# Tokens of experts 1 to 7 fetched as rows by an indirect DMA and transposed, in place of products with the slot matrix

**Profiler page.** The page is one execution under the profiler, slowest core; times in us unless marked ns, Lnnn a source line. Parts: engine busy times, 40 slices in busy tenths (PEclk is TensorE's granted clock), DMA queues, the critical chain, the costliest instruction groups (busy, mean ns, idle before and its releaser), DMA issues.

```text
span 1557.0 us, 20945 instructions
## 1 busy us (share of the span) xinstructions
PE 1498.6 (96%) x7875; PEld 1259.2 (81%) x7875; DVE 1179.4 (76%) x1042; ACT 953.6 (61%) x874; POOL 14.2 (1%) x47
## 2 busy tenths in 40 slices
PE   8999999999897699999999999999999999999995
PEld 6887899998785588878878888887887887888884
DVE  6564644547565579898888888889888889888885
ACT  5444534436334377677767767776777767776774
POOL 2000000000000000000000000000000000000000
PEclk9999999999998799999999999999999999999997
DMA  9532365564420679999999999999999998998891
GB/s 299 182 122 96 131 206 162 189 204 152 145 82 28 257 268 373 357 328 374 372 312 372 371 324 364 363 344 333 390 333 333 377 368 317 373 370 286 303 359 73
DMA packets 203866, 427.88 MB, mean 275 GB/s; under 512 B 6832, under 2 KB 53936, under 8 KB 203808
## 3 DMA queue, kind: packets, MB, share of 16 engines
q1 hardware_dynamic: 202592, 423.65, 76.5%
q0 software_dynamic: 1216, 3.44, 0.9%
HBM read 426.02 MB, written 1.05 MB: 274 GB/s over the span
## 4 chain that ended last, share of the span: by engine, by line
PE 93%; DVE 4%; ACT 2%; issue 1%; DMA 0%; DVEq 0%; ACTq 0%; POOLq 0%
PE bank L1583 28%; PE bank L1585 27%; PE bank L1584 27%; PE bank L2006 2%; PE bank L2081 2%; PE bank L2007 1%; DVE wlo L936 1%; ACT whi L587 1%; PE bank L1699 1%; PE bank L1756 1%; PE bank L1598 1%; PE bank L1729 1%; PE bank L1846 0%; DVE X L1479 0%; PE bank L1700 0%
## 5 line engine op out<-in xcount | busy, mean ns | idle before, releaser
L936 DVE TENSOR_TENSOR wlo<-raw,whi 128x2048 fp32r<-128x2048 f32 x397 | 907.7, 2290 | 200.3 <-ACT whi L587 199.2
L587 ACT CAST whi<-raw 128x2048 fp32r<-128x2048 f32 x397 | 757.9, 1914 | 215.8 <-PE bank L1585 215.8
L1583 PE MATMUL bank<-whi,op_hi 128*128 128x512 f32 (+1 forms) x1176 | 445.3, 379 | 4.8 <-DVE op_lo L1271 1.8
L1585 PE MATMUL bank<-whi,op_lo 128*128 128x512 f32 (+1 forms) x1176 | 436.6, 371 | 0.0
L1584 PE MATMUL bank<-wlo,op_hi 128*128 128x512 f32 (+1 forms) x1176 | 436.5, 371 | 0.0
L1583 PEld LDWEIGHTS bank<-whi,op_hi 128*128 128x128 f32 x1176 | 223.5, 190 | 47.2 <-issue 4.0
L1585 PEld LDWEIGHTS bank<-whi,op_lo 128*128 128x128 f32 x1176 | 223.0, 190 | 38.7
L1584 PEld LDWEIGHTS bank<-wlo,op_hi 128*128 128x128 f32 x1176 | 223.5, 190 | 35.8
L1583 PE MATMUL bank<-whi,h2T_hi 128*128 128x512 f32 x544 | 215.2, 396 | 3.7 <-DVE attn L1026 2.7
L1585 PE MATMUL bank<-whi,h2T_lo 128*128 128x512 f32 x544 | 212.7, 391 | 0.0
L1584 PE MATMUL bank<-wlo,h2T_hi 128*128 128x512 f32 x544 | 212.7, 391 | 0.0
(11 more groups left out here) (281 smaller groups left out, 968.6 us busy)
## 6 DMA issues: line engine op xcount, KB each, us to landing
raw<-in_w_gate_up_moe_dram SPq DMA_DIRECT2D x223, 1024.0 KB, 7.0
raw<-in_w_down_moe_dram SPq DMA_DIRECT2D x109, 1024.0 KB, 6.9
raw<-in_w_gate_up_dense_dram SPq DMA_DIRECT2D x22, 1024.0 KB, 5.2
raw<-in_w_down_dense_dram SPq DMA_DIRECT2D x11, 1024.0 KB, 5.0
raw<-in_w_in_a_dram SPq DMA_DIRECT2D x10, 1024.0 KB, 13.5
raw<-in_w_out_dram SPq DMA_DIRECT2D x8, 1024.0 KB, 5.0
raw<-in_w_kv_shared_dram SPq DMA_DIRECT2D x6, 1024.0 KB, 5.2
raw<-in_w_mem_kv_dram SPq DMA_DIRECT2D x4, 1024.0 KB, 6.3
```

Of the source, the lines that this page charges most:

```text
L587: a.copy(whi[:, c % SPLIT, :], src).then_inc(hi_ready, 1)
L936: d.tensor_tensor(wlo[:, c % SPLIT, :], src, whi[:, c % SPLIT, :].bitcast(F32), ALU.subtract).then_inc(lo_ready, 1)
L1583: m.matmul(dst, sh, mh, start=start and i == 0, stop=False)
L1585: last = m.matmul(dst, sl, mh, start=False, stop=stop and i == n - 1)
```

**Old kernel.**

- time, median of 3 runs: 1557.16 us (1555.33 to 1557.88)
- profiled execution, its own time: 1558.88 us
- its span: 1557.0 us
- mean granted TensorE clock: 0.98 of full speed
- TensorE busy: 1498.6 us (96%)
- VectorE busy: 1179.4 us (76%)
- ScalarE busy: 953.6 us (61%)
- GpSimd busy: 14.2 us (1%)
- DMA: 427.88 MB, mean 275 GB/s
- chain that ended last: TensorE 93%, VectorE 4%, ScalarE 2%

**Computes.**

```python
def swiglu(h, w_gate_up, w_down):
    g, u = jnp.split(h @ w_gate_up, 2, axis=-1)
    return (jax.nn.silu(g) * u) @ w_down

def moe_swiglu(h, w_router, w_gate_up, w_down):
    B, S, D = h.shape                       # 1, 256, 1024
    t = h.reshape(B * S, D)
    logits = (t @ w_router).astype(jnp.float32)
    top_val, top_idx = lax.top_k(logits, TOP_K)          # 2 of 8
    gates = jax.nn.softmax(top_val, axis=-1)
    combine = jnp.sum(jax.nn.one_hot(top_idx, N_EXPERTS, dtype=jnp.float32) * gates[..., None], axis=1)
    y = jnp.zeros_like(t)
    for e in range(N_EXPERTS):
        y = y + combine[:, e:e + 1].astype(t.dtype) * swiglu(t, w_gate_up[e], w_down[e])
    return y.reshape(B, S, D)
```

**Patch.** GpSimd copies the normed tokens `hn` to DRAM once (two DMAs of 512 KB). For each expert e + 1, in step 5 of expert e, TensorE multiplies `slot_oh` with a column of token numbers and VectorE turns the result into integers; GpSimd then fetches the 128 rows by an indirect DMA into SBUF (over the first half of `hn`), and in step 6 TensorE transposes them, eight 128x128 blocks, into the two PSUM banks that the gather wrote. Expert 0 and the second pass keep the products.

```diff
--- before.py
+++ after.py
@@ -282,6 +282,11 @@
         member_bf = sb("member_bf", [P, NT, N_EXP], BF16)
         rank = sb("rank", [P, NT, N_EXP + 1])
         iota8 = sb("iota8", [P, N_EXP])
+        tok_f = sb("tok_f", [P, NT, 2])
+        tok_id = sb("tok_id", [P, NT, 2], F32R)
+        row_of = sb("row_of", [P, 1], I32)
+        hn_rows = nc.dram_tensor("hn_rows", (SEQ, D), F32).ap()
+        xg_rows = hn[:, 0, :]
         over = sb("over", [P, 2])
         over_i = sb("over_i", [P, 1], I32)
 
@@ -348,6 +353,8 @@
         ye_hi_ready, ye_lo_ready = sem("ye_hi_ready"), sem("ye_lo_ready")
         hn_hi_ready, hn_lo_ready = sem("hn_hi_ready"), sem("hn_lo_ready")
         slots_ready = sem("slots_ready")
+        hn_saved = sem("hn_saved")
+        rows_ready, rows_out, rows_in = sem("rows_ready"), sem("rows_out"), sem("rows_in")
         x_final = sem("x_final")
         out_done = sem("out_done")
         act_step, dve_step = sem("act_step"), sem("dve_step")
@@ -555,11 +562,20 @@
             pool.wait_ge(cum_ready, 1)
             g.iota(slot_no[:], pattern=[[1, SEQ]], base=0, channel_multiplier=0,
                    allow_small_or_imprecise_dtypes=True).then_inc(slots_ready, 1)
+            g.iota(tok_f[:], pattern=[[P, NT], [0, 2]], base=0, channel_multiplier=1,
+                   allow_small_or_imprecise_dtypes=True).then_inc(slots_ready, 1)
             pool.wait_ge(pv_ready, N0)
             pool.dma_start(mix_gain, mix_norm_g[1:2, :].to_broadcast([P, D])).then_inc(mix_gain_in, 16)
             load_gain(4, 16)
             load_gain(6, 22)
             load_gain(7, 28)
+            for t in range(NT):
+                pool.dma_start(hn_rows[P * t:P * (t + 1), :], hn[:, t, :]).then_inc(hn_saved, 16)
+            pool.wait_ge(hn_saved, 16 * NT)
+            for e in range(1, N_EXP):
+                pool.wait_ge(rows_out, e)
+                pool.indirect_dma_start(xg_rows, None, hn_rows,
+                                        bass.IndirectOffsetOnAxis(ap=row_of[:, 0:1], axis=0)).then_inc(rows_in, 16)
 
 
         @block.scalar
@@ -1523,6 +1539,9 @@
                         lo("G", j, 1)
                         lo("U", j, 0)
                         evac_T(j - 1)
+                        if j == 5 and ps == 0 and not final:
+                            dve.wait_ge(rows_ready, e + 1)
+                            d.tensor_copy(row_of[:], bank[2][:, 0:1]).then_inc(rows_out, 1)
                         lo("U", j, 1)
                         if j == 3 and not final:
 
@@ -1551,7 +1570,8 @@
                     add_back(N_EXP, i)
                 dve.wait_ge(x_added, ab + 4 * N_EXP)
 
-            dve.wait_ge(slots_ready, 1)
+            dve.wait_ge(slots_ready, 2)
+            d.tensor_copy(tok_id[:], tok_f[:])
             experts_dve(0)
             dve.wait_ge(route_ready, 1)
             flag = dve.value_load(over_i[0:1, 0:1], min_val=0, max_val=1)
@@ -2019,6 +2039,17 @@
                                                 slot_oh[:, t, :], slot_oh[:, t, :], t == 0, t == NT - 1)
                         last.then_inc(tb_ready, 1)
 
+                def gather_rows(e, waits):
+
+                    for i in range(2):
+                        pe.wait_ge(rows_in, 16 * e + 16)
+                        pe.wait_ge(*waits[i])
+                        b = bank[tb_bank(f"gather{i}")]
+                        for c in range(4):
+                            k = 4 * i + c
+                            last = m.transpose(b[:, P * c:P * (c + 1)], xg_rows[:, P * k:P * (k + 1)], ident[:])
+                        last.then_inc(tb_ready, 1)
+
                 def back(e):
 
                     pe.wait_ge(ye_lo_ready, 2 * (eb + e))
@@ -2086,9 +2117,17 @@
                     for j in range(MOE_STEPS):
 
                         pe.wait_ge(mul_done, hb + MOE_STEPS * e + max(j - 1, 0))
+                        if j == MOE_STEPS - 1 and ps == 0 and not final:
+                            pe.wait_ge(rows_out, e + 1)
                         up("G", j, 0)
                         if j:
                             h2_transposes(j - 1)
+                        if j == 5 and ps == 0 and not final:
+                            pe.wait_ge(oh_ready, e + 2)
+                            for t in range(NT):
+                                last = m.matmul(bank[2][:, 0:2], slot_oh[:, t, :], tok_id[:, t, :], start=t == 0,
+                                                stop=t == NT - 1)
+                            last.then_inc(rows_ready, 1)
                         up("G", j, 1)
                         up("U", j, 0)
                         if j == 0 and not first:
@@ -2099,7 +2138,9 @@
                                 last = m.transpose(bank[tb_bank("oneT")][:, P * t:P * (t + 1)],
                                                    slot_oh[:, t, :].bitcast(F32), ident[:])
                             last.then_inc(tb_ready, 1)
-                        if j == MOE_STEPS - 1 and not final:
+                        if j == MOE_STEPS - 1 and not final and ps == 0:
+                            gather_rows(e, [(h2_lo, hb + MOE_STEPS * e + 5), (h2_lo, hb + MOE_STEPS * e + 6)])
+                        elif j == MOE_STEPS - 1 and not final:
                             gather([[(oh_ready, ob + e + 2), (h2_lo, hb + MOE_STEPS * e + 5)],
                                     [(h2_lo, hb + MOE_STEPS * e + 6)]])
                         if j:
```

**Forecast.** TensorE was taken to set the pace in the expert stage. Per expert 3.52 - 0.70 - 0.25 = 2.6 us, times seven 18 us, less 3 us given back, left 15 us saved: 1542 us, range 1534 to 1554.

**Outcome.** New time over old: 0.988, so faster.

The changed kernel took 1536.11 us (median of 4 runs, 1535.93 to 1540.54), the kernel before beside it 1556.24 us (median of 4, 1552.9 to 1557.88): a ratio of 0.988, with a 95% interval of 0.9855 to 0.9905, 20.1 us less. The span of the profiled execution fell from 1557.0 to 1534.2 us, by 22.8 us.

A forecast was written before the change was run, and what follows sets the result against it.

The forecast's parts named there:

- TensorE's work: Experts 1 to 7: eight transposes and two token products replace 32 narrow products, saving 2.6 us each, 18 us in all.
- The fetch is hidden: Row copy per expert: lands within about 23 us, off TensorE's path; 128 packets over 16 engines take 1.5 us.
- The rival: Row fetch through one DMA engine or behind the weights: 5 to 10 us late per expert, about 1580 us; slower had 0.12.
- 3 us given back to VectorE: Behind the gather: VectorE loses some slack, waits at the back products grow; 3 us off the saving for all of it.

**Why the prediction was right in its direction and range, and where it missed.**

The forecast was 1542 us, from 1557.2, with 1534 to 1554 as its range. The kernel took 1536.1 us against 1556.2: 20.1 us less, where 15 had been forecast. The mechanism was right; one term had no ground and didn't come, and part of the time gained is luck of the run.

**The main cause: TensorE's work.** In the expert stage TensorE is the engine that the others wait for, and the change shortens it. The 32 narrow products of a gather took 3.52 us of it, the eight transposes in their place 0.79 us and the two token products 0.22 us, and the distance from one expert to the next fell from 124.88 to 122.43 us, 2.45 us in each of seven experts, 17.2 us in all. With the products put back and all else of the change kept, the distance was 125.1 us and the kernel took 1559.6 us against 1556.5 for the one before: the whole gain was gone. This step of the prediction held; it had 2.6 us per expert, 18 us in all. The eight transposes were put 0.09 us too cheap, scaled from a group of four that took 0.35 us, and the token products 0.03 us too dear.

**The fetch is hidden.** The prediction let the rows land within about 23 us of the request, through all 16 DMA engines. They landed 7.8 us after the issue (9.0 at most), about 14 us before they were needed. Without the fetch and its token products the distance was 122.21 us, 0.22 us less, which is those two products alone. The rival, rows through one DMA engine and 5 to 10 us late in each of seven experts, did not occur: 128 rows through one engine were priced at 24 us. Its price of about 1580 us was also at the low end of its own terms, 1557 - 18 + 35 to 70 = 1574 to 1609 us.

**The step that failed: 3 us given back to VectorE.** The prediction argued that VectorE, close behind TensorE after the gather, would use up its slack, and that TensorE's waits in front of the products that carry an expert's output back would grow; the 3 us were a guess without a row behind them. The waits did not grow: over all seven experts TensorE was idle there for 13.6 us in 21 places, before and after the change alike. One expert's such products, before and then after:

```profile
800.43 0.39 PE L2006 MATMUL bank<-op_hi,slot_ohT 128*128 128x512 f32 x1
...
802.11 0.50 PE L2006 MATMUL bank<-op_hi,slot_ohT 128*128 128x512 f32 x1 [0.61 <-DVE X L1479]
```

```profile
790.07 0.39 PE L2026 MATMUL bank<-op_hi,slot_ohT 128*128 128x512 f32 x1
...
791.74 0.50 PE L2026 MATMUL bank<-op_hi,slot_ohT 128*128 128x512 f32 x1 [0.61 <-DVE X L1495]
```

They start 19.78 us behind the end of the gather before (780.65) and 19.82 us after (770.25), and the wait in the middle is 0.61 us both times. VectorE's adds in the same place, before and then after:

```profile
801.30 1.41 DVE L1479 SCALAR_TENSOR_TENSOR X<-bank,comb,X 128x512 f32<-128x512 f32 x2 [1.57 <-PE bank L2007]
```

```profile
790.94 1.41 DVE L1495 SCALAR_TENSOR_TENSOR X<-bank,comb,X 128x512 f32<-128x512 f32 x2 [1.57 <-PE bank L2027]
```

VectorE had itself waited 1.57 us for the first of these products, both times. So TensorE's wait is for adds that can only start behind its own product, not for a VectorE that is late on the whole, and it neither grew nor shrank. VectorE had idled behind the gather because the gather's two halves reached it one after the other. VectorE's timeline before, then after:

```profile
779.69 0.69 DVE L1465 TENSOR_TENSOR op_lo<-bank,op_hi 128x512 fp32r<-128x512 f32 x1 [0.24 <-ACT op_hi L846]
781.48 0.69 DVE L1465 TENSOR_TENSOR op_lo<-bank,op_hi 128x512 fp32r<-128x512 f32 x1 [1.10 <-ACT op_hi L846]
783.28 2.29 DVE L936 TENSOR_TENSOR wlo<-raw,whi 128x2048 fp32r<-128x2048 f32 x1 [1.11 <-ACT whi L587]
```

```profile
771.69 1.28 DVE L1481 TENSOR_TENSOR op_lo<-bank,op_hi 128x512 fp32r<-128x512 f32 x2
773.01 2.29 DVE L952 TENSOR_TENSOR wlo<-raw,whi 128x2048 fp32r<-128x2048 f32 x1
```

Before, it waited 1.10 us for the second residual (`op_lo`) and 1.11 us for the split (`wlo`) that follows. After the change both halves come at once and the two residuals run back to back, at 771.69 us for 1.28 us; the same idle time that looked like slack to be lost was caused by the products, and went with them. The slack was real but all but exhausted: with six of the eight transposes left out as well, 0.65 us of TensorE's time, only 0.26 us arrived, because TensorE then stood waiting for VectorE's residual of the hidden layer (`h2T_lo`): 0.46 us from one product to the next in place of 0.23.

**What the forecast had no term for: the start of the experts.** 17.2 us of the 20.1 come from the experts. The other 3 come from ahead of them, and nothing in the change is known to make them. The five traces, of five kernels that are alike up to the experts but for small preparations, begin the experts at about 529.6 or about 534 to 535 us, with a mean granted TensorE clock of 0.90 or of 0.77 to 0.78 in the 30 us from 500 to 530; the profiled run after fell on the early one and the one before on the late one. Where the clock was at its lower level, the same products stood 0.42 us apart in place of 0.23. A kernel with the transposes but no fetch fell on the late one and took 1539.0 us, although its experts were faster than those of the changed kernel. The kernel before took 1553.4 to 1555.8 us in six of twelve runs and 1557.2 to 1558.5 in the other six; the changed one took about 1536 us three times and 1540.5 once. So these 3 us are, as far as is known, the luck of which level the few runs fell on; what decides it stays open. A fair figure for the change alone is the 17.2 us. The prediction's 15 us is that, with 0.15 us too much gain in each of seven experts and with the 3 us taken off that were never lost.

**What to carry to other kernels.**

Where one engine paces a loop, price a change by the spacing of instruction starts on that engine, not by their durations: the narrow products read 0.27 us each and stand 0.11 us apart. Before taking off something for a second engine that is close behind, ask whether its idle time comes from the work that goes away; and look for the chain that takes over, since here the next 0.65 us off TensorE brought 0.26. When the work ahead of a loop may run at two clocks, compare the loop's period in two traces as well as the totals: 2.45 us per expert repeated to a few hundredths in each trace, while the totals scattered by 5 us.

**What the runs showed of the hardware.**

- Transposes in a stream of products cost their spacing: two 128x128 transposes took 0.14 us, four 0.35 us, eight 0.79 us, from the first one's start to the next product's; from two to eight that is 0.11 us each, the same as the narrow products' 3.52 / 32 = 0.11 us. So the gain is the lower count, 8 for 32, and not a cheaper operation. The Trainium skill, TensorE: Matmul & The Clock Gate, section "Back-to-back issue gap", gives about 81 ns for 128 columns and 131 ns for 512 as the sustained spacing of pairs of a weight load and a product; here 128 columns stood 110 ns and 512 columns 227 ns apart, at a full granted clock, and the measurement decides.
- TensorE's granted clock was lower where it worked in short bursts ahead of the experts (mean 0.77 to 0.90 from 500 to 530 us), with the same 512-column products 0.42 us apart at the lower level and 0.23 us at full clock. It stayed at 1.00 from 700 to 1400 us, where TensorE was busy 697 of 700 us.
- An indirect DMA of 128 rows of 4 KB, beside a stream that moved 366 GB/s, landed in 6.6 to 9.0 us and cost TensorE next to nothing: with the fetch running and nobody reading it, an expert took 0.26 us longer than before, 0.22 us of which are the two token products on TensorE.
